# Order of the buffer places for the late weights: early places twice, then those under the forgetting heads, the small tiles' place last

**Profiler page.** The page is one execution under the profiler, slowest core; times in us unless marked ns, Lnnn a source line. Parts: engine busy times, 40 slices in busy tenths (PEclk is TensorE's granted clock), DMA queues, the critical chain, the costliest instruction groups (busy, mean ns, idle before and its releaser), DMA issues.

```text
span 970.5 us, 12013 instructions; the slowest of 8 cores (960.4 to 970.5 us)
## 1 busy us (share of the span) xinstructions
PE 810.5 (84%) x5044; PEld 505.3 (52%) x5044; DVE 320.5 (33%) x549; ACT 270.9 (28%) x471; POOL 57.1 (6%) x85
## 2 busy tenths in 40 slices
PE   1998999999999999999799899966666666666666
PEld 1778898888877887767587343311111111111111
DVE  3666766558354557354454311000000000000000
ACT  5754566354434354333342111100000000000000
POOL 0320000001000002000002000000000000000000
PEclk9997999999999999999799979999999999999999
DMA  9535576563333341227536769999999999999997
GB/s 286 195 111 164 171 222 200 147 170 108 113 109 114 109 122 45 72 66 246 185 108 239 277 200 340 349 335 336 349 343 340 338 350 337 340 350 340 342 339 286
DMA packets 40967, 223.12 MB, mean 230 GB/s; under 512 B 5467, under 2 KB 5723, under 8 KB 21201
## 3 DMA queue, kind: packets, MB, share of 16 engines
q1 hardware_dynamic: 37760, 216.55, 67.2%
q10 hardware_dynamic: 3153, 5.80, 2.1%
HBM read 221.77 MB, written 0.56 MB: 229 GB/s over the span
## 4 chain that ended last, share of the span: by engine, by line
PE 48%; DMA 40%; DVE 8%; ACT 2%; issue 1%; ACTq 0%; SPq 0%; DVEq 0%
PE psum L610 10%; PE psum L611 9%; PE psum L612 9%; DMA w_raw<-in_w_down 7%; DMA w_raw<-in_w_gate_up 7%; DMA split_raw<-in_w_gate_up 6%; PE psum L623 5%; DMA own_raw<-in_w_gate_up 4%; DMA tokens<-in_w_gate_up 4%; DMA big_raw<-in_w_gate_up 3%; DMA tokens<-in_w_down 3%; DMA own_raw<-in_w_down 3%; DMA w_raw<-in_w_proj 2%; DMA tokens<-in_x 2%; PE psum L883 2%; DVE w_lo L1329 1%
## 5 line engine op out<-in xcount | busy, mean ns | idle before, releaser
L610 PE MATMUL psum<-x_hi,w_hi 128*128 128x512 f32 x384 | 162.6, 423 | 0.0
L1329 DVE TENSOR_TENSOR w_lo<-w_raw,w_hi 128x1024 fp32r<-128x1024 f32 (+1 forms) x128 | 136.1, 1064 | 70.8 <-ACT w_hi L1026 70.7
L611 PE MATMUL psum<-x_lo,w_hi 128*128 128x512 f32 x384 | 151.9, 396 | 0.0
L612 PE MATMUL psum<-x_hi,w_lo 128*128 128x512 f32 x384 | 151.9, 396 | 0.0
L1026 ACT ACTIVATE w_hi<-w_raw 128x1024 fp32r<-128x1024 f32 (+1 forms) x128 | 117.8, 922 | 87.9 <-PE psum L629 37.3
L1624 DVE TENSOR_TENSOR act_prod<-psum,work 128x256 f32<-128x256 f32 x11 | 4.7, 425 | 344.7 <-ACT work L1309 344.7
L1304 ACT ACTIVATE work<-psum,small 128x512 f32<-128x512 f32 x11 | 7.6, 687 | 285.4 <-PE psum L623 285.4
L610 PEld LDWEIGHTS psum<-x_hi,w_hi 128*128 128x128 f32 x384 | 73.2, 191 | 18.9 <-issue 3.6
L612 PEld LDWEIGHTS psum<-x_hi,w_lo 128*128 128x128 f32 x384 | 73.0, 190 | 16.8
L623 PE MATMUL psum<-big_raw,work 128*64 128x512 f32 x232 | 55.6, 603 | 29.9 <-DMA big_raw<-in_w_gate_up 29.9
L611 PEld LDWEIGHTS psum<-x_lo,w_hi 128*128 128x128 f32 x384 | 73.5, 191 | 11.1
(11 more groups left out here) (287 smaller groups left out, 1078.6 us busy)
## 6 DMA issues: line engine op xcount, KB each, us to landing
w_raw<-in_w_proj SPq DMA_DIRECT2D x108, 512.0 KB, 4.0
big_raw<-in_w_gate_up SPq DMA_DIRECT2D x29, 1024.0 KB, 33.0
big_raw<-in_w_down SPq DMA_DIRECT2D x19, 1024.0 KB, 33.4
tokens<-in_w_gate_up SPq DMA_DIRECT2D x17, 1024.0 KB, 32.4
split_raw<-in_w_gate_up SPq DMA_DIRECT2D x12, 1024.0 KB, 33.2
extra_raw<-in_w_gate_up SPq DMA_DIRECT2D x10, 1024.0 KB, 33.5
out_raw<-in_w_gate_up SPq DMA_DIRECT2D x9, 1024.0 KB, 33.3
big_raw<-in_w_out SPq DMA_DIRECT2D x8, 1024.0 KB, 7.7
```

Of the source, the lines that this page charges most:

```text
L610: mm(dst, ahi, bhi, start=first, stop=False)
L611: mm(dst, ahi, blo, start=False, stop=False)
L612: return mm(dst, alo, bhi, start=False, stop=last)
L1329: tt(w_lo[:, s], raw_unit(u), w_hi[:, s].bitcast(F32), ALU.subtract).then_inc(lo_done, 1)
```

**Old kernel.**

| | us |
|---|---|
| median of 3 runs | 979.66 (978.24 to 980.0) |
| the profiled execution, its own time | 972.37 |
| its span, slowest core (core 5) | 970.5 |
| PE busy in the span | 810.5 |
| DVE busy | 320.5 |
| ACT busy | 270.9 |

**Computes.**

```
u = rms_norm(h, norm_mix)
p = u @ w_in
o_fox = forgetting_attention(fq, fk, fv, log_f)        # 6 heads
o_gdn = gated_deltanet(gqkv, gz, ga, gb, ...)          # 6 heads, chunks of 64
o_mem = memory_attention(mq, mk, mv)                   # 4 heads
mix = concat([o_fox, o_gdn, o_mem])
h = h + mix @ w_out                                    # w_out 2048 x 2048
gate, up = split(rms_norm(h, norm_ffn) @ w_gate_up)    # w_gate_up 2048 x 11264
h = h + (silu(gate) * up) @ w_down                     # w_down 5632 x 2048
```

**Patch.** The table of places gets another order. In the first round 19 places are used (the early seven, big0 to big7, ring0, split0 to split2). Then the early seven come a second time, then part0 and part1 for the first time, then the twelve freed places for the second time, then part2 for the first time; from there on the 22 places go round in that order. The waits of each place, the order of the blocks and all computation stay as they were.

Before, the order of the late blocks' places was: early seven, big0 to big7, ring0, split0 to split2, part0, part1; early seven, part2, and then round.

```diff
-FREED_PLACES = [*(f"big{i}" for i in range(RAW_BIG)), "ring0", "split0", "split1", "split2", "part0", "part1"]
-LATE_PLACES = ["part2"]
+FREED_PLACES = [*(f"big{i}" for i in range(RAW_BIG)), "ring0", "split0", "split1", "split2"]
+LATE_PLACES = ["part0", "part1", "part2"]
 PLACES = EARLY_PLACES + FREED_PLACES + LATE_PLACES


 def place_of(i):

     first = len(EARLY_PLACES) + len(FREED_PLACES)
-    return PLACES[i] if i < first else (EARLY_PLACES + LATE_PLACES + FREED_PLACES)[(i - first) % len(PLACES)]
+    return PLACES[i] if i < first else (EARLY_PLACES + LATE_PLACES[:2] + FREED_PLACES + LATE_PLACES[2:])[(i - first) % len(PLACES)]
```

**Effect.** The changed kernel took 973.62 us (median of 5 runs, 971.55 to 991.88), the kernel before 979.66 us beside it (5 runs, 978.24 to 981.94). The gain is thus 0.75%, or 7.4 us (5.2 to 9.6). 10.7 us, to 969.0 us, had been forecast; 972.29 us lies in the range that was given (966.0 to 973.0 us), near its slow end.

A forecast was written before the change was run, and what follows sets the result against it. The prediction took the feed-forward weight transfers, at about 344 GB/s, to bound the kernel to its end. Filling the hole of 3.7 MB should take nearly all of 10.7 us off 979.66 us, giving 969.0 us (966.0 to 973.0).

The forecast's parts named there:

- The main cause: Issuing queue before part0: waits 27.9 us for the last forgetting head; seven 1 MB blocks could be issued between 538 and 554 us.
- the hole: DMA engines run dry between 552.5 and 570 us: 3.7 MB missing, worth 10.7 us at the later rate.
- the move of part2: Queue behind part0 and part1: part2 moves back by twelve blocks, so its old wait of 14.1 us falls away.
- the transfers limit the kernel to its end: Feed-forward weights from 586 us: DMA engines fully busy at about 344 GB/s, so nearly all of the 10.7 us comes off.
- The way to a slower end: Queue sticks at a big place until 588 us, engines dry for 12 us, end about 982 us; chance of slower 0.03.

**Why the prediction was right, and its size too large.**

**The main cause, that the queue stood ahead of part0 while seven free places were behind it, is shown.** The kernel before let its one issuing queue wait 27.9 us for the last forgetting head, and its DMA engines ran dry (the hole below). The change puts seven transfers, whose places come free between 538 and 552 us, ahead of that wait, which lasted until 566 us, and the kernel became 0.75% faster (0.53 to 0.98%). With the changed order and that wait put back at its old point the ratio to before was 0.9991 (0.9978 to 1.0004). With the wait made longer, until the last DeltaNet heads, it was 1.0240.

**That the move of part2 adds little is shown too.** The forecast counted no gain for it. With part2 put back behind part1 the kernel stood at 0.9920 of before, against 0.9925 for the whole change; the intervals leave about 3 us either way.

**That the transfers limit the kernel to its end, so that bytes moved earlier come off the end, held.** With the hole filled (only the early places moved ahead), short (the wait put back at its old point) and long (a wait for the DeltaNet heads there), the eight cores had moved 23.8, 21.7 and 16.4 MB each between 500 and 586 us, and their mean spans were 961.0, 966.6 and 982.6 us. At the later rate of 342 GB/s the differences of bytes make 6 and 15 us; the spans differ by 5.6 and 16.0 us. The cores of one trace say the same: in that of before, the two that had moved the most by 586 us (276 and 277 GB/s) end first, at 960.4 and 961.0 us, and the other six end the later the less they had moved, down to 227 GB/s and 970.5 us. A lower granted clock of TensorE is no rival to this: with the long hole the clock from 549 to 566 us was 1.00 on six of the eight cores, and all eight ended late (975.9 to 990.3 us).

**The way to a slower end that had been named, that the queue sticks at a big place and the engines run dry behind it, did not come.** The wait for the forgetting head ended between 558 and 564 us, the queue went on to the big places, and from 566 to 586 us the slowest core moved 341 GB/s with a DMA share of 1.00.

**The term that was mis-sized is the hole: 3.7 MB, worth 10.7 us, read from one core, the slowest.** So 969.0 us was forecast where 972.29 us was measured. Two things were wrong with it.

First, the other cores had lost less. From 549 to 566 us the eight cores of before moved 178, 164, 181, 225, 203, 185, 172 and 209 GB/s, 190 on the mean, and from 566 to 586 us 325 on the mean. Against 342 GB/s, (342 - 190) times 17 us and (342 - 325) times 20 us are missing, 2.9 MB or 8.5 us. Core 5, on which the forecast rested, had moved the least of the eight by 586 us (227 GB/s from 500 us on, against 231 to 277 on the others). Its neighbour, core 4, came out of its hole earlier and for a while moved more than its later share. Core 4 of before, then core 5 of before, between 555 and 575 us (columns as in the stretches above):

```profile
555.00:560.00 5.00, 4.68 (x38) 2.42 (x36) 0.81 (x4) 0.80 (x3) 0.00 (x0) 1.00 0.33 74
560.00:565.00 5.00, 4.42 (x36) 1.53 (x34) 0.47 (x2) 1.08 (x4) 0.00 (x0) 1.00 1.00 416
565.00:570.00 5.00, 4.58 (x44) 2.31 (x42) 0.48 (x2) 0.54 (x2) 0.00 (x0) 1.00 1.01 428
570.00:575.00 5.00, 4.49 (x34) 2.04 (x34) 0.65 (x3) 1.02 (x4) 0.00 (x0) 1.00 1.01 383
```

```profile
555.00:560.00 5.00, 2.74 (x17) 1.05 (x13) 2.15 (x8) 1.12 (x4) 0.00 (x0) 0.85 0.36 114
560.00:565.00 5.00, 5.00 (x25) 2.67 (x21) 0.47 (x2) 0.70 (x2) 0.00 (x0) 0.50 0.08 25
565.00:570.00 5.00, 4.68 (x19) 2.19 (x20) 0.70 (x3) 0.22 (x1) 0.00 (x0) 0.50 0.41 120
570.00:575.00 5.00, 4.42 (x26) 1.44 (x23) 0.47 (x2) 0.54 (x2) 0.00 (x0) 0.78 1.03 323
```

While core 5 stands at 25 and 120 GB/s, core 4 moves 416 and 428; once core 5 is back at 323, core 4 falls to 383, and later both have 342. Cores 6 and 7 do the same: from 560 to 570 us core 7 moved 419 and 423 GB/s, core 6 none and 167. In the run with the wait put back it was cores 0 and 5 that moved 421 and 426 GB/s in these 10 us, beside 84 and 99 on cores 1 and 4. So a part of what one core doesn't use goes to the other, and its hole is not lost whole.

The Trainium skill, HBM Reference, section Specifications (TRN2), says that the two cores of a memory domain share its bandwidth, that a core streaming alone reaches about 425 GB/s and that with both streaming each has about 358 GB/s. The traces agree with the 425 (416 to 428 while the neighbour moves at most 167 GB/s) and with a share for each; the share measured here is 342 GB/s, less than the 358 GB/s of the Trainium skill. Which cores form a pair is inferred from these rows and was not tested.

Second, the hole was filled at a lower rate than the later 342 to 344 GB/s that the forecast used. From 549 to 566 us the cores now move 299 GB/s on the mean, with a DMA share of 0.97 to 0.99. That leaves (342 - 299) times 17 us, 0.7 MB or 2.1 us, unused. It is not the slower occasion: with part2 put back, where the later rate was 342, the mean of these 17 us was 302 GB/s. Why busy engines moved less there was not tested.

Together 8.5 us less 2.1 us make 6.4 us for the mean core, as an estimate; 7.4 us (5.2 to 9.6) were measured for the slowest. The runs on the chip of the experiments have both: from the 13 runs of before to the 4 with only the early places moved ahead, those that count in the ratios, the mean of the eight cores' spans fell from 967.6 to 960.9 us, by 6.7 us, and the slowest core's from 971.8 to 964.2 us, by 7.6 us. So the slowest core there also came about 1 us closer to the others. In the changed kernel's own three runs, at the lower rate, it did not (4.1 us above the mean, against 4.2 us for before on that chip); that part stays open.

**What could not be read from two traces.** The spans before and after were equal, because the changed kernel's profile had come at about 337 GB/s in the feed-forward part and that of before at 342. On one chip, the kernel before and the kernel with part2 put back both showed 342 GB/s on core 4. So this difference came from the occasion, not from filling the hole. The times point the same way: the kernel before took 979.66 us beside the changed kernel, 974.29 us on the chip of the experiments and 972.37 us in its first trace.

**What to carry to other kernels.**

In a queue that issues in order, a transfer whose place is free should not stand behind one that must wait; look for the longest wait of the queue and for what behind it could go first. What that is worth is the bytes that the engines could have moved meanwhile, divided by the rate of the later stage, and only if that stage is bound by transfers to its end. Count these bytes over all the cores, not on the slowest one alone, since a neighbour may have used a part of the gap; and before reading a gain from two traces, compare a stage that the change doesn't touch.

**What the runs showed of the hardware that was not expected.**

A core that later moved 342 GB/s beside its neighbour moved 416 to 428 GB/s while the neighbour moved between none and 167 GB/s.

From 600 to 940 us the same feed-forward transfers ran at about 337 GB/s on one occasion and at 342 on others, on all eight cores, which is 5 us of 970 and nearly as much as the change is worth.

The granted clock of TensorE fell in the stretch of the hole, from 549 to 566 us, on four of eight cores of before (0.76 to 0.90, on core 5 down to 0.50, which is 1.2 of 2.4 GHz, for 10 us after a stretch with 2.74 of 5 us busy), on three of eight with the wait put back (0.70 to 0.76), and on none of sixteen with the hole filled, in the changed kernel and with part2 put back (1.00 on all). On core 5 of before the matmuls of the big places then took from 554.5 to 588.0 us, against 549.0 to 576.2 us on core 4, whose clock stayed at 1.00. The work of the heads and the output projection is the same in all of them; what links the two was not tested, and the longest hole did not bring the most of it (two of eight cores, 0.68 and 0.90).
